# Two row buffers instead of three for the dot rows of a retrieval layer, with their loads spread over more scatters

## The chip, the cores and the metric

The kernel runs on one core of one Trainium2 chip (eight cores, of which it uses one). The metric is the device time of one execution in microseconds (us), as the median of several runs: three for the kernel before.

The engines are named as the profile names them: PE (matrix products), DVE (elementwise work on vectors), ACT (activations and copies), POOL (the general-purpose engine, which also issues the gathers and scatters) and SP (which only issues transfers). A semaphore is a counter: an instruction raises it when it ends, another waits for a value.

## The reference

One layer on 256 tokens of width 2048: token mixing (stick-breaking attention and retention), a layer norm, then a feed-forward part that picks 16 experts of 16384 for each token and each of 8 heads. Only this last part is touched:

```python
cand = (s_top[:, :, 0, :, None] + s_top[:, :, 1, None, :]).reshape(n_tok, PEER_HEADS, PEER_TOPK * PEER_TOPK)
best, pos = lax.top_k(cand, PEER_TOPK)
gate = jax.nn.softmax(best, axis=-1)
...
u = jnp.take(expert_u, idx_b, axis=0)
act = jax.nn.gelu(jnp.einsum('thkd,td->thk', u, xb).astype(jnp.float32), approximate=False)
v = jnp.take(expert_v, idx_b, axis=0)
return jnp.einsum('thk,thkd->td', (g_b * act).astype(v.dtype), v)
```

`expert_u` and `expert_v` have 16384 rows of 2048 float32 numbers, 134 MB each.

## The kernel before

The kernel does not gather an expert row for each pick of each token, which would be 32768 rows twice. It computes the products of *all* experts with most tokens as dense matrix products, multiplies them with a matrix of gates that is zero wherever an expert was not picked, and multiplies the result with all of `expert_v`. Every float32 operand is split in a high and a low part (ACT makes the high part, DVE the low part), and PE adds up the products of the parts.

**The U phase** goes over `expert_u` in 64 *pairs* of 128-row tiles. SP loads a pair in four transfers of 512 KB into the four slots of `raw`, ACT writes eight pieces `split_hi`, DVE (POOL in the first 18 pairs) the eight pieces `split_lo`, and PE multiplies. A piece of `raw` is loaded anew once its low part is done (`lo_ready`), and PE frees the split buffers (`split_free`, four slots): so SP, ACT, DVE and PE are coupled within about a pair, and one that stands stops the others. ACT then applies the gelu and stores the values in `wexp`.

**The V phase** goes over `expert_v` in 256 *units* of 512 KB (12 buffers), split and multiplied in the same manner, with the gated `wexp` as the other operand (`wsplit`).

**The dot rows.** 32 tokens are left out of the dense U products. For them the rows are gathered: `load_u_row(j)`, an indirect transfer on POOL, brings 128 rows of `expert_u` (1 MB) into one of the buffers `u_rows`, and DVE multiplies it with `x1_own` (these tokens' inputs) and sums, in two halves (`dot(j, slot, 0)` and `dot(j, slot, 1)`, recorded as line L1624). There are 32 such steps, j = 0 to 31. In the program of DVE each stands inside a pair of the U phase, pair `DOT_AT + j`, between the low parts of that pair, behind a wait for the row (`u_row_in`). `load_u_row(j)` itself waits until the dots that used its buffer are done (`dot_used`).

**The scatter.** POOL also writes the gates: 192 indirect transfers (`gate_dram<-pick_n,places`, L2006), which need the picks. They start when DVE has the picks (`topk_done`), after POOL has moved the picks to the places where they are needed (`picked_in`, eight small transfers). `rows_at(h, b, k)` says after which scatter a row load is issued. After the last scatter POOL loads the gates back tile by tile (`load_gates`) and multiplies them into `wexp` (`apply_gates`): 32 pairs at once, the rest during the V phase. Then come the first rows of `expert_v` (`load_row`) for 64 tokens that are treated by rows in the V phase, their activations (`load_acts`), and the four small transfers that bring the finished dots to their place (`move_dots`). DVE waits for these in `weigh_dots`, which stands in its program between the low parts of the V phase (in the fourth group of V units), just ahead of `add_row(0)`.

`PREFETCH` is the pair from which SP puts a V unit between two pairs of the U phase. The first eight V buffers take the memory of `x1_own` and `u_rows`, so SP waits for all dots (`dot_used`) before the first.

Of the kernel before, what the change touches and what calls it, by code (L numbers as in the profile page):

```python
# [18 lines left out]
P = 128  # L19
SEQ, D = 256, 2048  # L20
# [6 lines left out]
PH, PKEYS, TOPK = 8, 128, 16  # L27
# [34 lines left out]
FULL, PART = 0, 1  # L62
HB = P // 2
DENSE = P + HB
OWN = HB // 2
UT = DENSE + OWN
DOT_SLOTS, DOT_AT, DOT_EVERY, DOT_FROM = 3, 20, 4, 12
DOTS = OWN * PKEYS // P
# [3 lines left out]
UNIT, UNITS, RING, AHEAD = 2 * COLS, 4, 12, 8  # L72
PREFETCH = 53
W_GROUP = 4
# [15 lines left out]
X1_OUT = 16 * TB * 2 * ROWS  # L90
# [14 lines left out]
def layer_kernel(nc, x, w_in, sb_norm_w, ret_norm_w, w_out, ln1_w, ln1_b, w_pq, sub_keys,  # L105
                 expert_u, expert_v, ln2_w, ln2_b, tables, small_tables, u_tiles, out):
    f32, f32r, u32 = mybir.dt.float32, mybir.dt.float32r, mybir.dt.uint32
    ACT, ALU, AX = mybir.ActivationFunctionType, mybir.AluOpType, mybir.AxisListType
    ctx = ExitStack()
    with ctx:  # L110
# [3 lines left out]
        def at(name, shape, dt, offset):  # L114
            return nc.alloc_sbuf_tensor_at(name, [P, *shape], dt, offset=offset)
# [4 lines left out]
        W0 = KEEP + 15872  # L120
# [79 lines left out]
        places_u = at("places_u", [2, P], u32, T0 + 2048)  # L200
        x1_own = at("x1_own", [D], f32, W0 + 98304)
        u_slots = [at(f"u_rows{i}", [D], f32, W0 + 98304 + 8192 + 8192 * i) for i in range(DOT_SLOTS)]

# [66 lines left out]
        picked_in, packed_in = sem("picked_in"), sem("packed_in")  # L270
# [67 lines left out]
        def _(sp):  # L338
# [107 lines left out]
            for k in range(RAWS):  # L446
                sp.wait_ge(lo_ready, Q_U - 2 * RAWS + 2 * k + 2)
                u_half(0, k)
            with sp.Fori(1, PREFETCH) as i:
                u_pair(i)  # L450
# [810 lines left out]
        def _(dve):  # L1261
# [358 lines left out]
            def dot(j, slot, half):  # L1620

                cols = slice(half * UNIT, half * UNIT + UNIT)
                part = u_slots[slot][:, cols]
                vec.scalar_tensor_tensor(out=part, in0=part, scalar=1.0, in1=x1_own[:, cols], op0=ALU.mult, op1=ALU.mult,  # L1624
                                         accum_out=dots[:, half, bass.ds(j, 1)]).then_inc(dot_used, 1)

            def u_pair(pair, parity, j=None, slot=None, landed=None):

                for k in (2, 3):
                    split_two(pair, parity, k)  # L1630
                    if j is not None and k == 2:
                        dve.wait_ge(u_row_in[slot], landed)
                        dot(j, slot, 0)
                add_halves(pair, 0, 2 * parity)
                for k in (4, 5):
                    split_two(pair, parity, k)
                    if j is not None and k == 4:
                        dot(j, slot, 1)

# [99 lines left out]

            dve.wait_ge(x1_out, X1_OUT)  # L1740
            with dve.Fori(PAIRS_A // 2, DOT_AT // 2) as i:
                for s in range(2):
                    u_pair(i * 2 + s, s)
            dve.wait_ge(picked_in, 128)
            dve.wait_ge(own_in, 64)
            with dve.Fori(0, DOTS // 6) as i:
                for n in range(6):
                    u_pair(i * 6 + (DOT_AT + n), n % 2, i * 6 + n, n % DOT_SLOTS, i * 32 + (16 * (n // DOT_SLOTS) + 16))
            for j in range(DOTS // 6 * 6, DOTS):
                u_pair(DOT_AT + j, j % 2, j, j % DOT_SLOTS, 16 * (j // DOT_SLOTS) + 16)  # L1750
            dve.wait_ge(dot_used, 2 * DOTS)
# [135 lines left out]
        def _(pool):  # L1887
# [65 lines left out]
            for n in range(6):  # L1953
# [13 lines left out]
                if n == 3:  # L1967
# [21 lines left out]
                    def load_u_row(j):  # L1989

                        if j >= DOT_SLOTS:
                            pool.wait_ge(dot_used, 2 * (j - DOT_SLOTS) + 2)
                        eng.indirect_dma_start(u_slots[j % DOT_SLOTS][:, :], None, u_v,
                                               bass.IndirectOffsetOnAxis(ap=dot_rows[:, j:j + 1], axis=0)
                                               ).then_inc(u_row_in[j % DOT_SLOTS], 16)

                    def rows_at(h, b, k):

                        n = h * sum(per_head) + b * TOPK + k - h * TOPK
                        j = DOT_SLOTS + (n - DOT_FROM) // DOT_EVERY  # L2000
                        return j if n >= DOT_FROM and n % DOT_EVERY == 0 and j < DOTS else 0

# [24 lines left out]
                    pool.wait_ge(zeroed, 16 * ZEROS)  # L2027
                    pool.wait_ge(x1_out, X1_OUT)
                    load_u_row(0)
                    for g in range(4):  # L2030
                        eng.dma_start(x1_own[OWN * g:OWN * g + OWN, :], x1_dram[P - OWN:P, PART, :]).then_inc(own_in, 16)
                    for j in range(1, DOT_SLOTS):
                        load_u_row(j)
                    for h in range(PH):
                        for b in range(TB):
# [4 lines left out]
                            scatter(h, b)  # L2040
                    for j in range(DOT_SLOTS + (PH * sum(per_head) - DOT_FROM) // DOT_EVERY, DOTS):
                        load_u_row(j)
# [48 lines left out]
                    for pair in range(APPLIED_AHEAD):  # L2091
                        apply_gates(pair)
                    pool.wait_ge(v_free, 1)
                    for bank in range(4):
                        pool.wait_ge(act_out[bank], 16 + 8 * PAIRS)
                    for j in range(2):
                        load_row(j)
                    for k in range(2):
# [80 lines left out]
```

## Time and profile before

| | before |
|---|---|
| median of 3 runs | 1875.09 us |
| lowest, highest | 1873.04, 1878.88 us |
| the profiled execution's own time | 1878.88 us |
| its span, first to last instruction | 1877.1 us |
| PE busy | 1787.3 us (95%) |
| DVE busy | 1351.5 us (72%) |
| POOL busy | 1035.5 us (55%) |
| ACT busy | 1014.9 us (54%) |
| mean granted clock of PE | 0.979 |

Times in the trace are in us from the start of the span. A row of the timeline has the start, the duration, the engine, the line and the operation; in brackets stands how long the engine was idle before it and what ended that. `x4` means that like instructions were merged. "issue" is time in which nothing that the profile shows was waited for.

### The profile page before, as it was taken

To read this page: it belongs to the slowest core of one execution; us is meant where nothing else is said; L and a number is where in the kernel's file an instruction comes from. 1 tells how busy PE (TensorE), PEld (TensorE's weight loads), DVE (VectorE), ACT (ScalarE), POOL (GpSimd) and SP (SyncE) were. 2 spreads that over 40 slices of the span, in tenths; PEclk is the share of its full clock that TensorE was granted. 3 is DMA by queue.
4 is the path that set the end of the run, shared out by engine and by line. 5 is a ranking of instruction groups with operands and counts; after the bars stand their busy time and mean duration, and the time that the engine had idled before them with its cause. 6 is when DMAs were issued, how large, how long until landed. Compare 5 with 4: busy or idle time off the path is not lost. (4 is left out here: it accounts for less than half of the span.)

```text
span 1877.1 us, 30507 instructions
## 1 busy us (share of the span) xinstructions
PE 1787.3 (95%) x9326; PEld 1559.3 (83%) x9326; DVE 1351.5 (72%) x2047; ACT 1014.9 (54%) x1846; POOL 1035.5 (55%) x736
## 2 busy tenths in 40 slices
PE   9999999999999999999999999871999999999996
PEld 8888888888888999899999999850888888888884
DVE  4555676768567656678778765451999999888888
ACT  4455555545565665556656565440555555555553
POOL 0000231200488999788888888787665664444315
PEclk9999999999999999999999999985999999999998
DMA  7777776565656666999999999874999999999993
GB/s 245 235 241 223 231 240 204 181 206 159 218 170 182 204 205 210 308 310 322 315 311 319 311 256 261 202 246 142 346 404 358 393 374 362 389 389 365 372 346 91
DMA packets 198571, 508.93 MB, mean 271 GB/s; under 512 B 63312, under 2 KB 65552, under 8 KB 185264
## 3 DMA queue, kind: packets, MB, share of 16 engines
q1 hardware_dynamic: 131744, 391.04, 60.9%
q0 software_dynamic: 48336, 115.14, 19.7%
q10 hardware_dynamic: 18432, 2.11, 0.8%
q8 instruction: 20, 0.33, 0.1%
q14 instruction: 39, 0.32, 0.1%
HBM read 488.01 MB, written 18.97 MB: 270 GB/s over the span
## 5 line engine op out<-in xcount | busy, mean ns | idle before, releaser
L761 PE MATMUL ps<-act_both,split_hi 128*128 128x448 f32 x2048 | 463.9, 368 | 5.4 <-ACT split_hi L1071 5.3
L1071 ACT ACTIVATE split_hi<-raw 128x512 fp32r<-128x512 f32 x512 | 308.5, 626 | 233.7 <-PE ps L767 187.2
L1193 ACT ACTIVATE v_hi<-v_tile 128x1024 fp32r<-128x1024 f32 x248 | 263.6, 1065 | 303.6 <-PE ps L802 297.2
L761 PEld LDWEIGHTS ps<-act_both,split_hi 128*128 128x128 f32 x2048 | 366.7, 189 | 31.7 <-ACT split_hi L1071 7.0
L2006 POOL DMA_INDIRECT gate_dram<-pick_n,places x192 | 324.1, 1688 | 60.7 <-issue 60.7
L1268 DVE TENSOR_TENSOR split_lo<-raw,split_hi 128x512 fp32r<-128x512 f32 x304 | 232.5, 771 | 162.0 <-ACT split_hi L858 160.9
L1771 DVE TENSOR_TENSOR v_lo<-v_tile,v_hi 128x1024 fp32r<-128x1024 f32 x248 | 310.1, 1277 | 53.7 <-ACT v_hi L1193 52.8
L858 ACT ACTIVATE split_hi<-raw 128x512 fp32r<-128x512 f32 x344 | 217.1, 633 | 225.4 <-PE ps L516 223.5
L1527 DVE TENSOR_TENSOR split_lo<-raw,split_hi 128x512 fp32r<-128x512 f32 x368 | 247.3, 690 | 125.1 <-ACT split_hi L1071 106.2
L767 PEld LDWEIGHTS ps<-act_both,split_lo 128*128 128x128 f32 x2048 | 268.8, 191 | 10.2 <-DVE split_lo L1527 1.5
L514 PE MATMUL ps<-split_hi,act_both 128*128 128x512 f32 x688 | 274.5, 399 | 1.3 <-DVE act_both L1281 0.8
L767 PE MATMUL ps<-act_both,split_lo 128*128 128x224 f32 x2048 | 269.5, 274 | 1.4 <-DVE split_lo L1527 1.1
L516 PE MATMUL ps<-split_hi,act_both 128*128 128x512 f32 x688 | 268.5, 390 | 0.0
L515 PE MATMUL ps<-split_lo,act_both 128*128 128x512 f32 x688 | 267.9, 389 | 0.0
L514 PE MATMUL ps<-v_hi,wsplit 128*128 128x512 f32 x496 | 194.3, 392 | 60.9 <-DVE v_lo L1771 51.3
L2066 POOL DMA_INDIRECT rows<-in_expert_v,picked x64 | 114.5, 1790 | 218.1 <-DVE row_sum L1803 211.0
L515 PE MATMUL ps<-v_lo,wsplit 128*128 128x512 f32 x504 | 197.0, 391 | 0.0
L802 PE MATMUL ps<-v_lo,wsplit 128*128 128x512 f32 x504 | 196.6, 390 | 0.0
L516 PE MATMUL ps<-v_hi,wsplit 128*128 128x512 f32 x496 | 193.8, 391 | 0.0
L801 PE MATMUL ps<-v_hi,wsplit 128*128 128x512 f32 x496 | 193.5, 390 | 0.0
L1971 POOL TENSOR_TENSOR split_lo<-raw,split_hi 128x512 fp32r<-128x512 f32 x144 | 182.2, 1324 | 9.4 <-ACT split_hi L1071 9.3
L514 PEld LDWEIGHTS ps<-v_hi,wsplit 128*128 128x128 f32 x496 | 93.6, 189 | 81.3 <-DVE v_lo L1771 50.3
(228 smaller groups left out, 2346.4 us busy)
## 6 DMA issues: line engine op xcount, KB each, us to landing
raw<-in_u_tiles SPq DMA_DIRECT2D x256, 512.0 KB
v_tile<-in_expert_v SPq DMA_DIRECT2D x256, 512.0 KB
raw<-in_w_in SPq DMA_DIRECT2D x112, 512.0 KB
raw<-in_w_out SPq DMA_DIRECT2D x32, 512.0 KB
raw<-in_w_pq SPq DMA_DIRECT2D x32, 512.0 KB
gate_dram<-zeros SPq DMA_DIRECT2D x24, 512.0 KB, 5.6
gates<-gate_dram POOLq DMA_DIRECT2D x64, 192.0 KB
gate_dram<-pick_n,places POOLq DMA_INDIRECT x192
```

Of the source, the lines that this page charges most:

```text
L514: nc.tensor.matmul(acc, l_hi, r_hi, start=first, stop=False)
L515: nc.tensor.matmul(acc, l_hi, r_lo, start=False, stop=False)
L516: return nc.tensor.matmul(acc, l_lo, r_hi, start=False, stop=last)
L761: return nc.tensor.matmul(ps[:, bank, 0:2 * UT].rearrange("p (a t) -> p a t", a=2), split_hi[:, q % SPLITS, i * P:(i + 1) * P], act_both[: ...
L767: return nc.tensor.matmul(ps[:, bank, 0:UT], split_lo[:, q % SPLITS, i * P:(i + 1) * P], act_hi[:, k, 0:UT], start=False, stop=False)
L858: nc.scalar.activation(split_hi[:, q % SPLITS, :], raw[:, q // 2, q % 2, :], ACT.Copy).then_inc(hi_ready, 1)
L1071: nc.scalar.activation(split_hi[:, q % SPLITS, :], raw[:, q // 2, q % 2, :], ACT.Copy).then_inc(hi_ready, 1)
L1193: nc.scalar.activation(v_hi[:, unit % UNITS, :], v_tiles[unit % RING][:, :], ACT.Copy).then_inc(v_hi_ready, 1)
L1268: vec.tensor_tensor(split_lo[:, q % SPLITS, :], raw[:, q // 2, q % 2, :], split_hi[:, q % SPLITS, :].bitcast(f32), ALU.subtract).then_inc( ...
L1527: vec.tensor_tensor(split_lo[:, q % SPLITS, :], raw[:, q // 2 % RAWS, q % 2, :], split_hi[:, q % SPLITS, :].bitcast(f32), ALU.subtract).th ...
L1771: vec.tensor_tensor(v_lo[unit % RING][:, :], v_tiles[unit % RING][:, :], v_hi[:, unit % UNITS, :].bitcast(f32), ALU.subtract).then_inc(v_l ...
L2006: eng.indirect_dma_start(gate_dram, bass.IndirectOffsetOnAxis(ap=places[:, b, k:k + 1], axis=0), pick_n[:, 2, b, k:k + 1], None, compute_o ...
```

## The change

- `DOT_SLOTS` goes from 3 to 2 and `DOT_AT` from 20 to 22: two row buffers, and the dots stand in pairs 22 to 53 instead of 20 to 51. `x1_own` lies 8 KB further on in memory.
- `rows_at` puts a row load behind every sixth scatter, from the 25th on (before: every fourth, from the 13th on). The last two loads stand behind the last scatter.
- `x1_own` is loaded by SP, between pairs 20 and 21, instead of by POOL.
- DVE waits for `picked_in` before the rest of pair 18 instead of before pair 20.
- `PREFETCH` goes from 53 to 55.
- The first two `load_row` stand ahead of the wait for the last stored activations, instead of behind it.

```diff
-DOT_SLOTS, DOT_AT, DOT_EVERY, DOT_FROM = 3, 20, 4, 12
+DOT_SLOTS, DOT_AT = 2, 22
...
-PREFETCH = 53
+PREFETCH = 55
...
-            with sp.Fori(1, PREFETCH) as i:
+            with sp.Fori(1, DOT_AT - 1) as i:
+                u_pair(i)
+            sp.wait_ge(picked_in, 128)
+            sp.wait_ge(topk_done, 2)
+            sp.wait_ge(x1_out, X1_OUT)
+            for g in range(4):
+                sp.dma_start(x1_own[OWN * g:OWN * g + OWN, :], x1_dram[P - OWN:P, PART, :]).then_inc(own_in, 16)
+            with sp.Fori(DOT_AT - 1, PREFETCH) as i:
                 u_pair(i)
...
                     if j is not None and k == 2:
-                        dve.wait_ge(u_row_in[slot], landed)
-                        dot(j, slot, 0)
+                        dve.wait_ge(u_row_in[parity], pair * 8 - (DOT_AT + parity) * 8 + 16)
+                        dot(j, parity, 0)
...
             dve.wait_ge(x1_out, X1_OUT)
+            dve.wait_ge(picked_in, 128)
             with dve.Fori(PAIRS_A // 2, DOT_AT // 2) as i:
                 for s in range(2):
                     u_pair(i * 2 + s, s)
-            dve.wait_ge(picked_in, 128)
             dve.wait_ge(own_in, 64)
...
-                        j = DOT_SLOTS + (n - DOT_FROM) // DOT_EVERY
-                        return j if n >= DOT_FROM and n % DOT_EVERY == 0 and j < DOTS else 0
+                        j = DOT_SLOTS + (n - 24) // 6
+                        return j if n >= 24 and n % 6 == 0 and j < DOTS else 0
...
-                    pool.wait_ge(x1_out, X1_OUT)
-                    load_u_row(0)
-                    for g in range(4):
-                        eng.dma_start(x1_own[OWN * g:OWN * g + OWN, :], x1_dram[P - OWN:P, PART, :]).then_inc(own_in, 16)
-                    for j in range(1, DOT_SLOTS):
+                    for j in range(DOT_SLOTS):
                         load_u_row(j)
...
                     pool.wait_ge(v_free, 1)
+                    for j in range(2):
+                        load_row(j)
                     for bank in range(4):
                         pool.wait_ge(act_out[bank], 16 + 8 * PAIRS)
-                    for j in range(2):
-                        load_row(j)
```

The order of POOL's instructions where the row loads and the scatters start, before (u_rows_150 to 152 are the row buffers, gate_dram the scatter's target):

```order
L2026 DMA pick_n<-pick_n 64x8x8
L1993 DMA u_rows_150<-in_expert_u,dot_rows 128x2048
L2031 DMA x_own<-x_dram 32x2048 x4
L1993 DMA u_rows_151<-in_expert_u,dot_rows 128x2048
L1993 DMA u_rows_152<-in_expert_u,dot_rows 128x2048
L2006 DMA gate_dram<-pick_n,places 3145728x1 x13
L1993 DMA u_rows_150<-in_expert_u,dot_rows 128x2048
L2006 DMA gate_dram<-pick_n,places 3145728x1 x4
L1993 DMA u_rows_151<-in_expert_u,dot_rows 128x2048
```

and now:

```order
L2031 DMA pick_n<-pick_n 64x8x8
L1998 DMA u_rows_150<-in_expert_u,dot_rows 128x2048
L1998 DMA u_rows_151<-in_expert_u,dot_rows 128x2048
L2011 DMA gate_dram<-pick_n,places 3145728x1 x25
L1998 DMA u_rows_150<-in_expert_u,dot_rows 128x2048
L2011 DMA gate_dram<-pick_n,places 3145728x1 x6
L1998 DMA u_rows_151<-in_expert_u,dot_rows 128x2048
```

The groups of four scatters have become groups of six, and two rows instead of three are loaded ahead of the first. The end of the same stretch of POOL's program, before:

```order
L1993 DMA u_rows_151<-in_expert_u,dot_rows 128x2048
L2006 DMA gate_dram<-pick_n,places 3145728x1 x67
L2049 DMA gates_59<-gate_dram 128x384
```

and now:

```order
L1998 DMA u_rows_151<-in_expert_u,dot_rows 128x2048
L2011 DMA gate_dram<-pick_n,places 3145728x1 x6
L1998 DMA u_rows_150<-in_expert_u,dot_rows 128x2048
L2011 DMA gate_dram<-pick_n,places 3145728x1 x6
L1998 DMA u_rows_151<-in_expert_u,dot_rows 128x2048
L2011 DMA gate_dram<-pick_n,places 3145728x1 x5
L1998 DMA u_rows_150<-in_expert_u,dot_rows 128x2048
L1998 DMA u_rows_151<-in_expert_u,dot_rows 128x2048
L2050 DMA gates_59<-gate_dram 128x384
```

Before, 67 scatters stood behind the last row load; now the last two row loads stand behind all the scatters.

## Rows read from the trace of the kernel before

**Rows 1.** The page: busy time of each engine, its share, and its instructions.

```profile
PE 1787.3 (95%) x9326; PEld 1559.3 (83%) x9326; DVE 1351.5 (72%) x2047; ACT 1014.9 (54%) x1846; POOL 1035.5 (55%) x736
```

**Rows 2.** Timeline of PE: end of the U phase, start of the V phase, its stall.

```profile
1213.10 0.37 PE L761 MATMUL ps<-act_both,split_hi 128*128 128x448 f32 x1
1223.00 0.77 PE L514 MATMUL ps<-v_hi,wsplit 128*128 128x512 f32 x1 [9.52 <-issue]
...
1308.24 0.80 PE L514 MATMUL ps<-v_hi,wsplit 128*128 128x512 f32 x1 [49.88 <-DVE v_lo L1771]
```

**Rows 3.** Timeline of DVE: the wait for the dots in the V phase.

```profile
1250.43 1.80 DVE L1771 TENSOR_TENSOR v_lo<-v_tile,v_hi 128x1024 fp32r<-128x1024 f32 x1 [0.15 <-ACT v_hi L1193]
1304.84 0.47 DVE L1779 TENSOR_TENSOR picked_w<-dot_act,picked_gate 32x64 f32<-32x64 f32 x2 [52.61 <-DMA dot_act<-dots]
```

**Rows 4.** Timeline of POOL: start, first and last scatter, dots moved.

```profile
755.46 0.70 POOL L2026 DMA_DIRECT2D pick_n<-pick_n  x1 [4.21 <-DMA dot_rows<-places_u]
...
757.53 2.04 POOL L2031 DMA_DIRECT2D x_own<-x_dram  x4
...
762.49 1.64 POOL L2006 DMA_INDIRECT gate_dram<-pick_n,places  x1 [0.30 <-issue]
...
789.06 1.51 POOL L1993 DMA_INDIRECT u_rows<-in_expert_u,dot_rows  x1 [0.31 <-issue]
...
1209.63 1.92 POOL L2006 DMA_INDIRECT gate_dram<-pick_n,places  x1 [0.30 <-issue]
...
1299.42 2.07 POOL L2086 DMA_DIRECT2D dot_act<-dots  x4
```

**Rows 5.** Groups of POOL from 900 to 1000 us: busy us, mean ns, idle before.

```profile
L2006 POOL DMA_INDIRECT gate_dram<-pick_n,places x40 | 65.4, 1635 | 12.2 <-issue 12.2
L1993 POOL DMA_INDIRECT u_rows<-in_expert_u,dot_rows x10 | 20.3, 2030 | 3.0 <-issue 3.0
```

**Rows 6.** Groups of POOL over the whole span.

```profile
L2006 POOL DMA_INDIRECT gate_dram<-pick_n,places x192 | 324.1, 1688 | 60.7 <-issue 60.7
L1993 POOL DMA_INDIRECT u_rows<-in_expert_u,dot_rows x32 | 58.8, 1837 | 9.8 <-issue 9.1 <-DVE u_rows L1624 0.6
L2073 POOL DMA_INDIRECT picked_act<-act_dram,picked x64 | 104.9, 1639 | 19.5 <-issue 19.2 <-POOL wexp L2057 0.3
```

**Rows 7.** Scatters and row loads: duration min/median/max in ns, first and last start.

```profile
L2006 POOL DMA_INDIRECT gate_dram<-pick_n,places x192: 1551/1567/2604, 762.5 to 1209.6; - x192
L1993 POOL DMA_INDIRECT u_rows<-in_expert_u,dot_rows x32: 997/2029/2035, 756.5 to 1071.2; - x32
```

**Rows 8.** One pair: window, length, busy PE PEld DVE ACT POOL, clock, DMA share, GB/s.

```profile
894.00:904.09 10.09, 10.09 (x66) 9.57 (x65) 7.98 (x15) 6.09 (x14) 8.57 (x6) 1.00 0.99 301
1168.24:1178.33 10.09, 10.09 (x66) 9.57 (x65) 5.98 (x11) 6.09 (x15) 8.56 (x6) 1.00 1.00 262
```

**Rows 9.** Timeline of DVE: first halves of the dots of pairs 22 and 51.

```profile
793.84 1.22 DVE L1624 SCALAR_TENSOR_TENSOR u_rows<-u_rows,x_own 128x1024 f32<-128x1024 f32 x1
...
1086.54 1.22 DVE L1624 SCALAR_TENSOR_TENSOR u_rows<-u_rows,x_own 128x1024 f32<-128x1024 f32 x1
```

**Rows 10.** Transfers of 1 MB by SP: count, size, median us from issue to landing.

```profile
ln_w<-in_ln_w SPq DMA_DIRECT2D x1, 1024.0 KB, 7.0
ln2w<-in_ln_w SPq DMA_DIRECT2D x1, 1024.0 KB, 11.2
```

**Rows 11.** Busy time in stretches with gaps of PE, columns as in rows 8.

```profile
770.00:775.00 5.00, 3.20 (x21) 2.79 (x20) 2.52 (x4) 1.15 (x2) 4.08 (x4) 1.00 1.00 397
...
1215.00:1220.00 5.00, 0.00 (x0) 0.00 (x0) 0.00 (x0) 0.54 (x2) 3.03 (x5) 0.62 0.39 118
...
1308.00:1312.00 4.00, 3.76 (x9) 3.03 (x10) 4.00 (x5) 0.00 (x0) 2.76 (x3) 0.53 0.57 176
```

**Rows 12.** Timeline of ACT: the last stored activations have landed.

```profile
1232.33 0.32 ACT L1182 ACTIVATE wsplit<-wexp 128x128 fp32r<-128x128 f32 x1 [3.77 <-DMA act_dram<-halves]
```

More of the change, by code:

```diff
@@ L200, in layer_kernel @@
         places_u = at("places_u", [2, P], u32, T0 + 2048)
-        x1_own = at("x1_own", [D], f32, W0 + 98304)
-        u_slots = [at(f"u_rows{i}", [D], f32, W0 + 98304 + 8192 + 8192 * i) for i in range(DOT_SLOTS)]
+        x1_own = at("x1_own", [D], f32, W0 + 98304 + 8192)
+        u_slots = [at(f"u_rows{i}", [D], f32, W0 + 98304 + 16384 + 8192 * i) for i in range(DOT_SLOTS)]
         ps = ctx.enter_context(nc.psum_tensor("ps", [P, 8, COLS], f32))
@@ L1625, in dot, with u_pair @@
                                          accum_out=dots[:, half, bass.ds(j, 1)]).then_inc(dot_used, 1)
-            def u_pair(pair, parity, j=None, slot=None, landed=None):
+            def u_pair(pair, parity, j=None):
                 for k in (2, 3):
@@ L1637, in u_pair @@
                     if j is not None and k == 4:
-                        dot(j, slot, 1)
+                        dot(j, parity, 1)
             def softmax_start():
@@ L1743, in _ @@
                     u_pair(i * 2 + s, s)
-            dve.wait_ge(picked_in, 128)
             dve.wait_ge(own_in, 64)
[L1746 to L1750, printed above, removed]
+            with dve.Fori(DOT_AT // 2, (DOT_AT + DOTS) // 2) as i:
+                for s in range(2):
+                    u_pair(i * 2 + s, s, i * 2 + (s - DOT_AT))
             dve.wait_ge(dot_used, 2 * DOTS)
@@ L2040, in _ @@
                             scatter(h, b)
-                    for j in range(DOT_SLOTS + (PH * sum(per_head) - DOT_FROM) // DOT_EVERY, DOTS):
+                    for j in range(DOT_SLOTS + (PH * sum(per_head) - 24) // 6, DOTS):
                         load_u_row(j)
```

## The prediction

> **What bounds the kernel now.** I read the page first: PE is busy for 1787.3 of 1877.1 us [rows 1], so the kernel is PE's work plus the places where PE stands. The timeline of PE shows where that is [rows 2]: the U phase ends at 1213.5 (1213.10 + 0.37), PE stands for 9.52 us, works on the V phase, stands again for 49.88 us, and goes on at 1308.24. From there to the end it is fed. The reader is to see that 59 us of standing lie in one place, the change of phase, and none in the U phase after its first pairs.
>
> Who ends these gaps? DVE stood 52.61 us for the transfer that moves the dots [rows 3], and POOL issued it at 1299.42, after its last scatter at 1209.63 and the gates behind that [rows 4]. So between 762 and 1308 the critical engine is POOL; PE runs ahead through the U phase and then waits for it. POOL's clock there is simple: a scatter costs 1.64 + 0.30 us of gap, a row load 2.03 + 0.30 (40 and 10 of them from 900 to 1000, [rows 5]), so four scatters and one load take 10.07 us. A pair of the U phase takes 10.09 us [rows 8]. The row for each dot thus comes at the rate at which DVE wants it, three buffers deep, and DVE never waits for one.
>
> **What the change does to that rate.** It puts six scatters instead of four between two loads, while DVE still wants one row for each pair. Six scatters and a load cost, by the means of the whole span (1.688 + 0.316 and 1.837 + 0.306, [rows 6]), 6 x 2.004 + 2.143 = 14.2 us. That is 4.1 us more than a pair. The row is late by that much more each pair; DVE stands at `u_row_in` with six further low parts of the pair and the next behind it, PE lacks them, ACT finds no free split buffer, and SP no free `raw`. The U phase slows down to POOL's rate from the pair of dot 3 or so to that of dot 29.
>
> The cost of one such period from both sides. Below: the shortest scatter and load anywhere are 1.551 and 0.997 [rows 7], 6 x 1.85 + 1.30 = 12.4 us. Above: 14.2, or 14.4 if loads cost the 2.03 of rows 5 and scatters their mean. DVE now stands during a quarter of the period, and what stretches POOL's instructions above their minimum seems to be DVE's work: where DVE is busy 7.98 of 10.09 us a load takes 2.03 us [rows 5, 8]. Taking off a quarter of the excess (0.15 us of a scatter, 0.85 of a load) gives 6 x 1.97 + 1.93 = 13.7 us. I take 13.7, near the means of the span, since three quarters of the period are as busy as before.
>
> On that excess the Trainium skill has a rule, in "SBUF — State Buffer", section "SBUF: two separate sides": VectorE and GpSimd take a shared port pair as an exclusive lock, for a whole instruction. By the strict reading every instruction issued while DVE stands is at its minimum (two of the seven), and the period would be some 13.5 us instead of 13.7, the end 5 us earlier.
>
> **The sum, step by step.**
> 1. POOL starts its scatters earlier: the four `x_own` (2.04 us) and one load (1.30) are gone from ahead of 762.49 [rows 4], so at 759.15.
> 2. The load of row 2 stands behind 25 scatters. The first 13 took 789.06 - 762.49 = 26.6 us, 2.04 each: 759.15 + 51 = 810.2.
> 3. Row 29 is 27 periods later: 810.2 + 27 x 13.7 = 1180.
> 4. A row lands some 8 us after its issue. No row shows it; a transfer of as many bytes took 7.0 and, under full load, 11.2 us [rows 10]. The lower is the nearer, since the slowed phase moves fewer bytes. Dot 29 then runs at 1188, its second half ends 6 us later; load 31 waits for that buffer, row 30 lands at 1200, and dot 31 follows one pair behind dot 30, at 1210.
> 5. Before, the first half of the dot of pair 51 was at 1086.54 [rows 9] and the U phase ended at 1213.5 [rows 2]: 126.9 us, or twelve pairs (121.1) and 5.8. Dot 31 now stands in pair 53, so ten pairs (100.9) follow, and PE, which is starved there and not half a pair behind, needs about 3.5 instead of 5.8: the U phase ends at 1314.5, 101 us later than before.
> 6. The gain against it: POOL is through with its scatters at about 1197 and with 32 gates 70 to 75 us later, long before 1314. The 9.52 us gap shrinks to about 1.5 (the first two split steps). The V phase of before, from 1223.00 to the end at 1877.1, was 654.1 us with the 49.88 us stall in it, and PE worked near half clock behind each gap (3.76 us at 0.53 behind the second, [rows 11], so 1.8 us lost, twice): 601 us without these.
> 7. The dots in the V phase: `move_dots` now comes after `v_free` (V start + 2.5), two loads (+6), the last activations landed (+9; before, 1232.3 - 1223.0, [rows 12]), eight `picked_act` at 1.64 + 0.30 (+25, [rows 6]), a load and the four transfers (+29, [rows 4]), landing (+33). Before, DVE reached that wait at 1252.2, 29 us after PE's V start, and PE ran dry 6 us later (1308.24 - 49.88 - 1223.00 = 35.4). DVE needs 3.4 us from the dots to PE's next product. So 36.4 against 35.4: 1 us of stall is left of the 50, at worst some 6.
>
> End: 1314.5 + 1.5 + 601 + 1 = 1918 us of span. The profiled execution's own time was 1.8 us above its span, hence 1920; it was the highest of the three runs, 3.8 above their median. Forecast for the median: **1916 us**, 2.2% slower.
>
> **The other edits.** DVE's wait for `picked_in` ahead of pair 18 costs some 6 us there: POOL's own wait for the same transfers was 4.21 us and ended at 755.46 [rows 4], and DVE, with only four low parts to do after the picks, is there somewhat sooner than POOL, which issues nine transfers first. Queued behind it are the low parts of pair 18, and PE for them. Without cover it is paid in full; here it falls ahead of the POOL-bound stretch, delays only when dot 2 is wanted, and is worth 0 (4 to 6 us if that stretch did not come). SP's four `x1_own` (1 MB, four issues) stand between pairs 20 and 21, at about 772, when the picks have landed; they put 3 to 4 us of transfer ahead of pair 21's tiles, where before the same megabyte from POOL at 757.53 was part of a burst with three rows that cost PE 1.8 us between 770 and 775 [rows 11]; also covered: 0, bound +-3. `PREFETCH` 55 loads V units two pairs later; they are wanted 80 us after: 0. The two early `load_row` are already counted in step 7; they wait for `v_free` in any case.
>
> On landing times the skill's "DMA: Bandwidth & Descriptors" ("Anatomy of one DMA — SWDGE (gpsimd) path") has a fit that gives an estimate of 4.4 us for a megabyte; by it the row would land 3.6 us sooner and the sum fall by that.
>
> **The rivals.**
> - *POOL at its floor.* With DVE standing, POOL's instructions fall to their shortest and the period to 12.4 us. For it: the load's minimum is half its median [rows 7]. Against: in the stretch without dots, with DVE at 5.98 of 10.09 us, POOL's five scatters still took all the 10.09 us, 8.57 of them busy [rows 8], so fewer DVE instructions did not speed it up. 27 x 1.3 = 35 us less: 1881 us.
> - *Not slower.* The same mechanism, with the saving at the change of phase larger than the loss. The end moves by 27 us for each us of period, so it is even at 13.7 - 41/27 = 12.2 us. That needs scatters at 1.8 us with their gap, under every one of the 192 [rows 7]. Or rows are not waited for at all, and POOL's start 3.3 us earlier is all that is left: 1872 us. Against it: a load every seven instructions and a dot every pair are fixed by the program, and no third buffer holds back a row.
> - *The clock falls in each gap.* PE now stands 3.6 us of each period. A gap of 1.8 us left the granted clock at 1.00, in one of 9.5 us it fell (0.62 over 5 us inside it), and behind the long one PE worked at 0.53, close to the lower of its two levels, 1.2 GHz [rows 11]. If it falls each time and comes back as soon as there, a pair costs 1.8 us more, 11.9 us, still under 13.7: nothing. If it stays down through the pairs, a pair is some 20 us, and the time above 2050.
> - *The change of phase keeps its stall* because `move_dots` comes later than step 7 says: up to 6 us, 1922.
>
> **Chances.** Forecast (with the last rival in it) 0.80, its own range 1896 to 1935 (period 13.0 to 14.4, landing 7 to 11); POOL at its floor 0.10; not slower 0.06; clock stays down 0.04. About 0.3% (5.6 us) is what a measurement can tell from no change. The floor case straddles that limit: I put 0.03 of it to the same. Faster 0.03, same 0.06, slower 0.91. The range reaches down to the floor case: 1881 to 1937.
>
> **What would show it.** Right: DVE waits for "DMA u_rows" (or "issue") before L1631 about 27 times, 3 to 4 us each; PE gaps of that size through about 830 to 1200; load starts 13.7 us apart; the U phase ends near 1314; PE's stall in the V phase is gone, and POOL waits long for `v_free`. Wrong: loads under 12.4 us apart, a U phase that ends before 1275, PE clock at 0.5 over whole pairs, or a V stall over 10 us.

## The result, and the profile after

The changed kernel takes 1944.94 us (median of 4 runs, 1941.05 to 1950.26) against 1876.99 us (four runs of the kernel before): a ratio of 1.0357, 95% interval 1.0311 to 1.0404. It is slower, as forecast, but by 68 us and not by 41, and 1944.9 lies above the stated range, which ended at 1937.

PE's waits over the whole span (line, releaser: us in all, times, longest) show that the standing has moved from the change of phase [rows 2] into the U phase. 66.4 of the 77.8 us lie before 1205 us, 11.4 behind it:

```profile
PE ps L774 <- DVE split_lo L1534: 77.8, 35, 4.9
PE ps L521 <- DVE v_lo L1776: 5.3, 1, 5.3
```

And DVE's waits say what it waits for there:

```profile
DVE u_rows L1631 <- DMA u_rows<-in_expert_u,dot_rows: 133.5, 26, 7.6
...
DVE picked_w L1784 <- DMA dot_act<-dots: 3.2, 1, 3.2
```

The second of these was 52.61 us before [rows 3]; the first did not exist. In POOL's timeline six scatters now lie between two row loads:

```profile
947.68 1.49 POOL L1998 DMA_INDIRECT u_rows<-in_expert_u,dot_rows  x1 [0.30 <-issue]
...
961.59 1.77 POOL L1998 DMA_INDIRECT u_rows<-in_expert_u,dot_rows  x1 [0.30 <-issue]
...
975.38 1.49 POOL L1998 DMA_INDIRECT u_rows<-in_expert_u,dot_rows  x1 [0.30 <-issue]
...
989.05 1.77 POOL L1998 DMA_INDIRECT u_rows<-in_expert_u,dot_rows  x1 [0.30 <-issue]
```

That is 13.8 us from load to load ((989.05 - 947.68) / 3), against a pair of 10.09 us [rows 8]. DVE's timeline in the same stretch shows a dot that waited 7.36 us for its row, about 10 us after the load at 947.68:

```profile
957.41 1.23 DVE L1631 SCALAR_TENSOR_TENSOR u_rows<-u_rows,x_own 128x1024 f32<-128x1024 f32 x1 [7.36 <-DMA u_rows<-in_expert_u,dot_rows]
```

What the forecast did not have is in the stretches behind the last row load (window, length, then busy us of PE, PEld, DVE, ACT, POOL, granted clock, DMA share, GB/s):

```profile
1210.00:1230.00 20.00, 15.05 (x92) 13.43 (x91) 19.41 (x17) 8.98 (x21) 15.92 (x21) 1.00 0.79 250
1230.00:1250.00 20.00, 17.47 (x94) 15.42 (x92) 20.00 (x16) 9.06 (x19) 16.81 (x21) 0.91 0.85 275
1250.00:1270.00 20.00, 16.09 (x93) 14.16 (x93) 20.00 (x16) 9.14 (x21) 16.37 (x22) 1.00 0.89 300
1270.00:1285.00 15.00, 15.00 (x96) 14.20 (x96) 10.87 (x19) 9.12 (x21) 1.80 (x3) 1.00 0.94 317
```

No row is awaited any more, yet PE is busy for only 48.6 of 60 us, and DVE, with little but low parts left to do, is busy all the time. The groups of DVE and of POOL from 1215 to 1278 us (busy us, mean ns) say why:

```profile
L1534 DVE TENSOR_TENSOR split_lo<-raw,split_hi 128x512 fp32r<-128x512 f32 x39 | 56.4, 1495 | 1.2 <-ACT split_hi L1078 1.2
```

```profile
L2058 POOL TENSOR_TENSOR wexp<-wexp,gates 128x384 f32<-128x384 f32 x29 | 30.1, 1040 | 0.9 <-DMA gates<-gate_dram 0.4
```

A low part takes 1.50 us there. Without the gate products it takes 0.69, in the kernel before from 1110 to 1173 us:

```profile
L1527 DVE TENSOR_TENSOR split_lo<-raw,split_hi 128x512 fp32r<-128x512 f32 x50 | 34.1, 694 | 25.5 <-ACT split_hi L1071 22.2 <-issue 3.3
```

In the kernel before, the 32 gate products came when the U phase was over (the first at 1218.44, PE's last work of the U phase at 1213.10). Now they run from 1208.84 to 1271.3, and the U phase goes on to 1336.6 beside them. What that costs PE is read from the dot of row 31 to PE's first work of the V phase, 121.70 us:

```profile
1215.28 1.21 DVE L1631 SCALAR_TENSOR_TENSOR u_rows<-u_rows,x_own 128x1024 f32<-128x1024 f32 x1
...
1336.98 0.47 PE L521 MATMUL ps<-v_hi,wsplit 128*128 128x512 f32 x1
```

### The profile page after: what moved, and what is told of

Its sections match the earlier page's. It is cut to its first block, busy times and chain, and to the rows that moved or that the text cites. A ratio compares the mean times of both kernels' runs of the same rounds, so it can differ in the third digit from the quotient of the medians.

```text
span 1944.3 us, 30584 instructions
## 1 busy us (share of the span) xinstructions
PE 1834.1 (94%) x9326; PEld 1590.6 (82%) x9326; DVE 1356.7 (70%) x2047; ACT 1015.9 (52%) x1846; POOL 1022.5 (53%) x732
## 4 chain that ended last, share of the span: by engine, by line
PE 65%; POOL 20%; issue 7%; DVE 5%; DMA 2%; ACT 1%; DVEq 0%; POOLq 0%; ACTq 0%; SPq 0%
POOL gate_dram L2011 15%; PE ps L521 14%; PE ps L523 14%; PE ps L522 14%; PE ps L768 6%; PE ps L808 6%; PE ps L809 6%; PE ps L774 4%; POOL u_rows L1998 2%; POOL split_lo L1976 2%; DVE split_lo L1534 2%; DMA u_rows<-in_expert_u,dot_rows 1%; DVE v_lo L1835 1%; DVE pick_n L1713 1%; PE ps L511 0%
## 5 line engine op out<-in xcount | busy, mean ns | idle before, releaser
L768 PE MATMUL ps<-act_both,split_hi 128*128 128x448 f32 x2048 | 484.8, 381 | 0.0
L768 PEld LDWEIGHTS ps<-act_both,split_hi 128*128 128x128 f32 x2048 | 386.3, 199 | 27.8 <-ACT split_hi L1078 0.3
L774 PE MATMUL ps<-act_both,split_lo 128*128 128x224 f32 x2048 | 291.5, 285 | 81.7 <-DVE split_lo L1534 77.8
L774 PEld LDWEIGHTS ps<-act_both,split_lo 128*128 128x128 f32 x2048 | 281.3, 199 | 103.6 <-DVE split_lo L1534 89.3
L2011 POOL DMA_INDIRECT gate_dram<-pick_n,places x192 | 332.0, 1729 | 58.5 <-issue 58.5
L1776 DVE TENSOR_TENSOR v_lo<-v_tile,v_hi 128x1024 fp32r<-128x1024 f32 x248 | 303.1, 1247 | 62.0 <-ACT v_hi L1200 60.8
L1275 DVE TENSOR_TENSOR split_lo<-raw,split_hi 128x512 fp32r<-128x512 f32 x304 | 231.6, 768 | 162.8 <-ACT split_hi L865 161.9
L1534 DVE TENSOR_TENSOR split_lo<-raw,split_hi 128x512 fp32r<-128x512 f32 x368 | 274.6, 777 | 82.1 <-ACT split_hi L1078 69.8
L2067 POOL DMA_INDIRECT rows<-in_expert_v,picked x64 | 109.9, 1717 | 294.5 <-DVE row_sum L1808 216.8
L1631 DVE SCALAR_TENSOR_TENSOR u_rows<-u_rows,x_own 128x1024 f32<-128x1024 f32 x64 | 79.5, 1242 | 139.0 <-DMA u_rows<-in_expert_u,dot_rows 133.5
```

What stands on the lines that cost most here:

```text
L768: return nc.tensor.matmul(ps[:, bank, 0:2 * UT].rearrange("p (a t) -> p a t", a=2), split_hi[:, q % SPLITS, i * P:(i + 1) * P], act_both[: ...
L774: return nc.tensor.matmul(ps[:, bank, 0:UT], split_lo[:, q % SPLITS, i * P:(i + 1) * P], act_hi[:, k, 0:UT], start=False, stop=False)
L1534: vec.tensor_tensor(split_lo[:, q % SPLITS, :], raw[:, q // 2 % RAWS, q % 2, :], split_hi[:, q % SPLITS, :].bitcast(f32), ALU.subtract).th ...
L1776: vec.tensor_tensor(v_lo[unit % RING][:, :], v_tiles[unit % RING][:, :], v_hi[:, unit % UNITS, :].bitcast(f32), ALU.subtract).then_inc(v_l ...
L2011: eng.indirect_dma_start(gate_dram, bass.IndirectOffsetOnAxis(ap=places[:, b, k:k + 1], axis=0), pick_n[:, 2, b, k:k + 1], None, compute_o ...
```

## The experiments

Two theories had to be told apart for each part of the loss. For the U phase: the *rate* of the row loads (six scatters between two), against the *number of buffers* (two instead of three). For the stretch behind it: POOL's *products*, which hold up DVE, against the *transfers* of the gates. Ratios are to the runs of the kernel before that were made beside them; they are what to compare, since the kernel before itself had medians of 1877 to 1881 us in these batches. Single moments of two traces cannot be compared to better than about 10 us: the first row load stood anywhere from 751.09 to 762.99 us, and kernels with the same program up to there differed by nearly as much. So lengths of stretches are compared below.

### Two buffers, every fourth scatter

```diff
-                        j = DOT_SLOTS + (n - 24) // 6
-                        return j if n >= 24 and n % 6 == 0 and j < DOTS else 0
+                        j = DOT_SLOTS + (n - 24) // 4
+                        return j if n >= 24 and n % 4 == 0 and j < DOTS else 0
```

> The changed kernel with two row buffers, but a row load behind every fourth scatter (from the 25th on) instead of every sixth. Theory (the rate of the row loads, 13.7 us for six scatters and a load against 10.1 us for a pair, is what slows the U phase): the loads come 10.1 us apart again, DVE waits for rows under 15 us in all (133.5 us now), the U phase ends near 1220 us, the stall at the change of phase comes back (some 50 us), and the time is 1870 to 1885 us. Rival (two buffers are too few: a load waits for its buffer and lands some 9 us later): DVE still waits for over 80 us in all and the time stays above 1920 us.

Measured: 1880.73 us, ratio 0.9988 (0.9963 to 1.0013, ten runs). All of the loss is gone, with two buffers, the dots in pairs 22 to 53 and every other edit in place. The V phase begins at 1228.9 instead of 1223.00, and the first row load of this trace is about as much later (762.99 instead of 756.47). DVE waits 18.3 us for rows, and the old stall is back:

```profile
PE ps L521 <- DVE v_lo L1776: 48.8, 1, 48.8
...
PE ps L521 <- issue: 4.5, 1, 4.5
```

DVE's wait was a little over the 15 us that I had put as the limit. It cost nothing that shows, but the stall would hide a small cost in the U phase. For the loss of the changed kernel the rate decides, not the buffers.

### Three buffers, every sixth scatter

```diff
-DOT_SLOTS, DOT_AT, DOT_EVERY, DOT_FROM = 3, 20, 4, 12
+DOT_SLOTS, DOT_AT, DOT_EVERY, DOT_FROM = 3, 20, 6, 12
```

> The kernel before, three row buffers, but a row load behind every sixth scatter (from the 13th on). Theory (rate of the loads): load 3 at 789, load 31 near 1173, its dot near 1182 in pair 51, twelve more pairs, of which those beside the gate products on POOL are stretched by some 17 us: U phase ends near 1324, time 1925 to 1940 us. Rival (number of buffers decides): within 1870 to 1885 us.

Measured: 1927.98 us, ratio 1.0262 (1.0234 to 1.0289). The kernel before with this one number changed loses most of what the whole change does; DVE waits for rows as long as in the changed kernel:

```profile
DVE u_rows L1624 <- DMA u_rows<-in_expert_u,dot_rows: 131.6, 27, 9.3
...
DVE picked_w L1779 <- DMA dot_act<-dots: 11.8, 1, 11.8
```

The median is as expected, the way to it not in all parts. (The traced execution is the fastest of the five, 1917.51 us.) The last load was at 1172.78, as forecast, but the gate products beside the U phase cost it nothing: from the dot of row 31 (1180.81) the V phase began 124.46 us later, at 1305.27; the kernel before, without products there, took 126.9 us from this dot to the end of the U phase. Low parts took 1.08 us from 1215 to 1278, where the changed kernel had 1.50, and PE was busy throughout:

```profile
L1527 DVE TENSOR_TENSOR split_lo<-raw,split_hi 128x512 fp32r<-128x512 f32 x52 | 54.1, 1076 | 7.5 <-ACT split_hi L1071 7.4
```

```profile
1210.00:1270.00 60.00, 60.00 (x383) 57.05 (x382) 53.57 (x60) 35.94 (x83) 43.08 (x52) 1.00 0.98 342
```

POOL is less dense here than in the changed kernel: 43.1 of the 60 us from 1210 to 1270 against 49.1, and 2.30 us from product to product ((1279.20 - 1207.96) / 31) against 1.98 ((1270.30 - 1208.84) / 31). It waits for gate tiles 12 times, 14.5 us in all, against 3 times and 6.6 us; why the tiles come later was not tried. So a product beside a low part costs DVE time, but PE only where DVE's slack is used up. That slack is about 3.8 us of a pair, 10.09 less 8 low parts and 2 sums (6.3 us). Part of the time saved went to a longer stall in the V phase, 8.5 us.

### The first 32 gate products cut down

Leaves out most of the gate product of the first 32 pairs.

```diff
-                        part = wexp[:, 2 * pair:2 * pair + 2, :]
-                        eng.tensor_tensor(part, part, gates[slot][:, :, :], ALU.mult).then_inc(applied, 1)
+                        cols = 4 if pair < APPLIED_AHEAD else DENSE
+                        part = wexp[:, 2 * pair:2 * pair + 2, 0:cols]
+                        eng.tensor_tensor(part, part, gates[slot][:, :, 0:cols], ALU.mult).then_inc(applied, 1)
```

> The changed kernel; the first 32 gate products on POOL take 4 of 192 columns instead of all (so most of the product is left out there), the loads of the gates stay. Theory (POOL's products with SBUF operands hold up DVE's low parts, 1.50 us instead of 0.69 each from 1215 to 1278): the low parts take 0.69 us there, the U phase ends 15 to 18 us earlier, and the time falls to 1925 to 1931 us. Rival (the transfers of the gates are what slows the stretch): low parts stay at 1.5 us or PE waits for raw data, time within 3 us of the changed kernel, 1942 to 1948 us.

Measured: 1927.8 us, ratio 1.0253 (1.0227 to 1.0279). The transfers of the gates were all there, and the low parts from 1215 to 1278 us are back at 0.69 us:

```profile
L1534 DVE TENSOR_TENSOR split_lo<-raw,split_hi 128x512 fp32r<-128x512 f32 x51 | 34.8, 692 | 25.7 <-ACT split_hi L1078 25.7
```

So it is the products and not the transfers. From the dot of row 31 (its first half at 1206.00) the V phase began 106.05 us later (1312.05), where the changed kernel needed 121.7: the products cost 15.7 us there. By the medians it is 17 us (1944.94 to 1927.8), by the ratios 20.

```profile
1206.00 1.22 DVE L1631 SCALAR_TENSOR_TENSOR u_rows<-u_rows,x_own 128x1024 f32<-128x1024 f32 x1
...
1312.05 0.47 PE L521 MATMUL ps<-v_hi,wsplit 128*128 128x512 f32 x1
```

### The same products, spread

Each of the first 32 products waits for two more low parts than the one before it, counted from the end of pair 53.

```diff
                         pool.wait_ge(gelu_done, pair * 2 + 2)
+                        if pair < APPLIED_AHEAD:
+                            pool.wait_ge(lo_ready, Q_U + 8 * (DOT_AT + DOTS) + 2 * pair)
```

> The changed kernel; each of the first 32 gate products waits for two more low parts than the one before (from pair 54 on), so they spread over eight pairs instead of six and a half, at 2.5 us instead of 2.0 us. Theory (what counts is DVE's time: 8 low parts and 2 sums are 6.3 us of a pair's 10.1, and each gate product adds at most one product time, 4 to a pair): DVE's stretch per product is the same, some 0.8 us, 32 x 0.8 = 26 us over 81 us with 30 us of slack, so PE waits for under 5 us there and the time is 1926 to 1934 us. Rival (the wait makes it later for the V phase, or the stretch per product is larger): 1942 us or more.

Measured: 1929.63 us, ratio 1.0243 (1.0203 to 1.0282). All the products are done, beside the same U phase, and PE waited 0.2 us for DVE from 1205 to 1330. The stretch from the dot of row 31 (1214.72) to the V phase (1320.77) is again 106.05 us. The low parts show the price that is still paid, out of slack: 0.87 us instead of 0.69.

```profile
L1534 DVE TENSOR_TENSOR split_lo<-raw,split_hi 128x512 fp32r<-128x512 f32 x50 | 42.3, 871 | 15.2 <-ACT split_hi L1078 15.1
```

By count, 50 x (0.871 - 0.692) = 9 us over the window from 1215 to 1278: 0.36 us for each of 25 products, not the 0.8 that I had expected. In the changed kernel the same count gives 39 x (1.495 - 0.692) / 29 = 1.08 us. Two things changed with this edit, and they were not tried apart. The products are further apart, 2.5 instead of 2.0 us. And each now starts when a low part has ended: of the 28.5 us that POOL stood before products in this window, the end of a low part ended 26.1.

### Fewer products ahead of the rows

```diff
-APPLIED_AHEAD = 32
+APPLIED_AHEAD = 8
```

In the changed kernel:

> The changed kernel with APPLIED_AHEAD 8: 8 gate products instead of 32 beside the U phase, the others in the V phase. Theory (the products beside the U phase cost 17 us there): a quarter of that is left, the time falls by 11 to 15 us, ratio 1.026 to 1.030. Rival (in the V phase, where DVE is busier, each product costs as much): ratio 1.033 or more.

Measured: 1935.81 us, ratio 1.0288 (1.0252 to 1.0324), inside the expected band. From the dot of row 31 (1216.53) to the V phase (1324.86) it is 108.33 us, 2.3 more than without the products. In the V phase the products moved there cost nothing that shows: from its start to the end it is 608.4 us, against 607.3 in the changed kernel.

### The first rows behind the last activations again

```diff
-                    for j in range(2):
-                        load_row(j)
                     for bank in range(4):
                         pool.wait_ge(act_out[bank], 16 + 8 * PAIRS)
+                    for j in range(2):
+                        load_row(j)
```

> The changed kernel with the first two row loads behind the wait for the last activations again, as before the change. Theory (they fill a wait of 7.0 us that POOL has anyway, and DVE waited 3.2 us for the dots in the changed kernel): DVE's wait grows to 5 to 7 us, PE stands 0 to 3 us more, time 0 to 3 us longer than the changed kernel (1943 to 1950 us). Rival (the move was worth as much as the wait, 7 us): 1951 us or more.

Measured: 1948.81 us, ratio 1.0354 (1.0317 to 1.0392), the same as the changed kernel's 1.0357. In the trace DVE's wait for the dots is 11.7 instead of 3.2 us and PE's stall 8.4 instead of 5.3, more than expected for DVE and as expected for PE; 3 us cannot be told in the time. So this edit is worth about 3 us at the stall, in the right direction. From the dot of row 31 (1218.53) to the V phase (1337.5) this kernel, with the products at full rate, took 119.0 us: they cost 13 us in this trace and 15.7 in the other.

### Every fifth scatter

```diff
-DOT_SLOTS, DOT_AT, DOT_EVERY, DOT_FROM = 3, 20, 4, 12
+DOT_SLOTS, DOT_AT, DOT_EVERY, DOT_FROM = 3, 20, 5, 12
```

> The kernel before with a row load behind every fifth scatter. Theory (the U phase is held to the loads' period, some 11.9 us; break-even with the old end at 12.2): load 31 near 1122, its dot near 1131, 124.6 us more of U phase and some 13 us of stretch by the gate products beside it: U phase ends near 1269 instead of 1213, the stall of 49.9 us at the change of phase is nearly gone, and the two nearly cancel: time within 0.5% of the kernel before, ratio 0.994 to 1.004. Rival (the loss grows in proportion to the scatters between two loads, half of what every sixth costs): ratio 1.011 to 1.015.

Measured: 1885.05 us, ratio 1.0019 (0.9998 to 1.0041, twelve runs). This is the break-even of the prediction (12.2 us) put to the test: a period of 11.97 us ((1125.11 - 789.99) / 28, the loads of rows 3 and 31) slows the U phase, DVE waits 79.5 us for rows, the V phase begins at 1259.88 instead of 1223.00, and all that comes back at the change of phase, where the stall of 49.88 us [rows 2] shrinks to 11.6:

```profile
PE ps L767 <- DVE split_lo L1527: 28.4, 13, 4.7
PE ps L514 <- DVE v_lo L1771: 15.9, 4, 11.6
```

The loss is not proportional to the scatters between loads; it begins where the slack of the change of phase is used up.

### DVE's early wait for the picks

```diff
             dve.wait_ge(x1_out, X1_OUT)
+            dve.wait_ge(picked_in, 128)
             with dve.Fori(PAIRS_A // 2, DOT_AT // 2) as i:
                 for s in range(2):
                     u_pair(i * 2 + s, s)
-            dve.wait_ge(picked_in, 128)
```

> The kernel before with DVE's wait for picked_in ahead of the rest of pair 18 instead of ahead of pair 20. Theory: DVE stands 5 to 6 us there and PE a little less, and the stall at the change of phase shrinks by as much, since POOL sets when that ends: ratio 0.998 to 1.002. Rival (the wait is paid in full): ratio 1.002 to 1.004.

Measured in the kernel before: 1883.73 us, ratio 1.0006 (0.9986 to 1.0026). The wait is there, 5.5 us, and POOL, which does not notice it, still sets the end. The interval's upper end, 1.0026, is at the foot of the rival's 1.002 to 1.004, so the rival is unlikely rather than excluded.

```profile
DVE split_lo L1527 <- DMA dot_rows<-places_u: 5.5, 1, 5.5
```

### A version that beats both

What the prediction read of the kernel before (POOL's chain of scatters, 32 gate products, rows and dots ends the stall of 49.9 us) says where there is something to gain: gates out of that chain. Three kernels, from the kernel before. Two with `APPLIED_AHEAD` 16 and 8, and one with 8 and two moves:

```diff
-APPLIED_AHEAD = 32
+APPLIED_AHEAD = 8
...
                     for slot in range(GATE_SLOTS):
                         load_gates(slot)
+                    move_dots()
...
                     pool.wait_ge(v_free, 1)
+                    for j in range(2):
+                        load_row(j)
                     for bank in range(4):
                         pool.wait_ge(act_out[bank], 16 + 8 * PAIRS)
-                    for j in range(2):
-                        load_row(j)
...
-                    move_dots()
```

> The kernel before with APPLIED_AHEAD 16 instead of 32. Theory: 16 gate steps of 2.1 us leave the chain ahead of the dots, the stall falls from 49.9 to some 16 us, ratio 0.981 to 0.984. Rival (the chain is not what ends the stall): ratio above 0.99.

> The kernel before with APPLIED_AHEAD 8 instead of 32: POOL multiplies 8 pairs of gates ahead of the first rows of the V phase instead of 32, the others between the row loads. Theory (POOL's chain scatters, 32 gates, rows, dots ends the 49.9 us stall of PE; 24 gate steps at 2.1 us leave it): dots land near 1260 instead of 1304, PE's stall falls to 5 to 10 us, and the time falls by 40 to 46 us, ratio 0.975 to 0.979. Rival (the V phase needs the gates earlier than they come, or the rows come late there): PE waits for low parts or wsplit all through the V phase, and over half of the gain is lost, ratio above 0.988.

> The kernel before with APPLIED_AHEAD 8, the four small transfers of the dots ahead of the first gate product, and the first two row loads ahead of the wait for the last activations. Theory: the dots are there before DVE asks, and what is left is the wait for the first activations and rows: 3 to 6 us less stall than with APPLIED_AHEAD 8 alone, ratio 0.972 to 0.977. Rival (the eight loads of activations, behind the same wait, are last anyway): same as with APPLIED_AHEAD 8 alone.

| | ratio | 95% interval | median us |
|---|---|---|---|
| 16 products ahead | 0.9844 | 0.9808 to 0.9880 | 1851.75 |
| 8 products ahead | 0.9791 | 0.9763 to 0.9820 | 1842.90 |
| 8 ahead, dots and rows early | 0.9741 | 0.9714 to 0.9768 | 1829.81 |

The first two came out a hair above what was expected (at most 0.984 and 0.979), the third inside. With 8 products ahead the dots reach DVE at 1267.57, not at 1260 as I had worked out, after a wait of 11.4 us, and PE still stands 8.1 us there. With the dots and rows moved too, that stall is down to 0.9 us. What stands first in it is the other gap at the change of phase, the one that was 9.52 us before [rows 2] and is 10.72 us now:

```profile
PE ps L514 <- issue: 10.7, 1, 10.7
PE ps L761 <- ACT split_hi L1071: 8.5, 3, 6.5
```

It waits for the first gated pair, whose product (1224.24) stands behind the last scatter (1214.26), the first gate tiles and now also the dots' four transfers (2.0 us). ACT's row says so:

```profile
1225.28 0.31 ACT L1182 ACTIVATE wsplit<-wexp 128x128 fp32r<-128x128 f32 x1 [10.89 <-POOL wexp L2057]
```

## Why the prediction was right in its direction and wrong in its size

- **What bounds the kernel** was right: POOL ends the stall at the change of phase, and taking 24 gate steps out of its chain takes some 39 us off the time (ratio 0.9791).
- **The rate, and its price.** Step 2, the load of row 2 at 810.2: it was at 808.69. Four other kernels with the same program up to there had it at 805.37 to 815.27, so to hit it within 2 us was in part luck. Step 3, the period, taken as 13.7 between 12.4 and 14.4: (1184.84 - 808.69) / 27 = 13.93, and row 29 was loaded at 1184.84 instead of 1180. In the four others the period was 13.71 to 13.88. A scatter with its gap, taken as 1.97, was 2.01 from 900 to 1000 us, a load, taken as 1.93, was 1.83.
- **The estimate by the lock.** The prediction put the period by the strict reading of the lock (two of seven instructions at their minimum) at some 13.5 us. Its own terms, with two sevenths of the excess taken off instead of a quarter, give 13.7, so the two readings do not differ. No trace with six scatters had a period under 13.71.
- **Step 4, the landing**, was taken as 8 us between 7.0 and 11.2; row 29's dot ran at 1194.33, 9.5 us after its load. With both, the dot of row 31 was at 1215.28 and not at 1210: 5.3 us of the miss. From the load of row 2 to this dot the sum has 399.8 us; it was 406.6 in this trace and 400.6 to 403.7 in the four others, so most of these 5.3 us belong to the traced execution and not to the change. The estimate by the Trainium skill's fit in "DMA: Bandwidth & Descriptors", section "Anatomy of one DMA — SWDGE (gpsimd) path", was 4.4 us for a megabyte. The row took 9.5, and the measured time decides; why it took longer was not tried.
- **The step that failed is step 6**, and with it step 5, which counts ten pairs at 10.09 us. Step 6 said that POOL would be through with 32 gates "long before 1314" and took this for a pure gain. It was read only from POOL's side: what 32 products of two SBUF operands beside DVE's low parts do to DVE was not asked, and stands in the sum at nothing. From the dot of row 31 to the V phase the sum has 104.5 + 1.5 = 106 us; without those products, or with them spread, it is 106.05, and with them at full rate 121.7. That is 15.7 us of the miss, the largest part, and it alone put the time outside the range: without the products the kernel took 1927.8 us. A low part took 1.50 instead of 0.69 us, which is 1.08 us for each product; a product took 1.04 us beside these low parts and 1.01 with DVE standing (15 of them from 1256 to 1300 us in the kernel before). The Trainium skill, in "SBUF — State Buffer", section "SBUF: two separate sides", says that where DVE has two SBUF inputs and POOL's instruction reads SBUF, the one that starts first gets the shared ports for its whole instruction and the other blocks. I had applied it to POOL's instructions and not to DVE's. The trace agrees for DVE; POOL's products show no such block.
- **Step 7, the change of phase**, allowed 1 us of stall and at worst 6: it was 5.3, at another place. PE waited for the second pair's `wsplit`, which ACT held until the last activations had landed; DVE's wait on that was 6.3 us. The dots cost DVE 3.2 us and PE nothing that shows. The last activations were stored at 1341.51 and let ACT go on at 1349.13, 7.6 us later; before, it was 4.6 us (1227.69 to 1232.33 [rows 12]), and PE stood no more than 1.5 us there. Why the landing takes longer here was not tried. 601 us for the rest was right: 1944.3 - 1336.98 = 607.3, of which 5.3 are the stall.
- The sum closes: 5.3 + 15.7 + 5.3 = 26.3 us between 1918 of span as forecast and 1944.3. The median was missed by 28.9 us; the rest is that the traced execution lay 1.5 us above the median and not 3.8, and its time 2.1 us above its span and not 1.8.
- **The signs.** As named: 26 waits of DVE for rows, loads 13.9 us apart, PE gaps (23 waits, 2.9 us in the mean, before 1205). Not as named: DVE's waits were 5.1 us in the mean and up to 7.6, not 3 to 4, and the U phase ended at 1336.6, not 1314.
- **The edits costed at nothing** show no cost: the early wait for the picks (5.9 us of DVE's time in the changed kernel; ratio 1.0006 alone, in the kernel before), and SP's load of `x1_own`, the two-slot buffers and `PREFETCH` together (0.9988 with every fourth scatter). Both runs have the stall of 49 us at the change of phase, which would hide a few us; in the changed kernel itself these edits were not taken back.
- **The rivals.** POOL at its floor: no, the period was longer than taken. Not slower: what every fifth scatter does, not every sixth. The clock: it did fall behind gaps (0.54 over 3.5 us behind one of 4.62 us, near the lower of its two levels, 1.2 GHz), and as that rival's first branch has it, PE's slower work was hidden in the period; from 980 to 984 it was at 1.00 again.

```profile
961.00:964.50 3.50, 3.50 (x12) 3.13 (x12) 2.71 (x5) 1.53 (x5) 2.89 (x3) 0.54 0.87 231
```

The range was too narrow above because its upper end held only the terms that I had listed, each at its worst; it had no room for a term that I costed at zero without asking what it collides with.

## What to carry to other kernels

Where two engines meet once per step, compare their periods by counting instructions between the meetings: four scatters and a load were 10.07 us against a pair of 10.09, and six were 13.9; three buffers did not help at six, and two did not hurt at four. When a slower phase moves work from behind it to beside it, cost that overlap for both engines, and spread such work over the slack instead of running it at full rate. And slack at a change of phase pays back a loss only up to its own size: every fifth scatter cost nothing that could be measured, every sixth 47 us (1927.98 against 1880.63).

## What the runs showed of the hardware that I had not expected

- A product on POOL with two SBUF operands and a low part on DVE (0.69 us alone) slow DVE far more than POOL: where POOL issues them 2.0 us apart, the low part takes 1.50 us, and POOL's product 1.04 against 1.01 with DVE standing. At one product in 2.5 us, each started at the end of a low part, the low part takes 0.87.
- The same number of products beside the same low parts cost PE nothing in one kernel (2.3 us apart, low parts at 1.08 us) and 15.7 and 13 us in two others (2.0 and 2.1 us apart, 1.50 and 1.40). That the density decides is argued from these; the moment at which a product starts within DVE's work was not held fixed.
- An indirect row load took 1.53 us of POOL's time where DVE stands part of the period (seven from 900 to 1000 us), and 2.03 with DVE busy 79% of the time [rows 5, 8]; the scatters went the other way, from 1.64 to 1.71 us.
